# Thirteen unread products taken out of the last expert group of each layer

## The edit

The four calls of `unread` in `last_group` are deleted, in both layers (the function builds both) and in both branches. The function itself and its other calls stay. Everything else, the waits included, is the same.

```
@@ -1167,15 +1167,11 @@
                 expand(FAST, n, 0, part(3 * g))
                 up = views(3 * g + 1)
                 expand(FAST, n, 1, up[:1], ((up_landed, 16 * (l + 1)),))
-                unread(1, 6)
                 expand(FAST, n, 1, up, ((up_landed, 16 * (l + 1)), landing(l, 3 * g + 1)), 1)
-                unread(1, 2)
                 hidden_turned(FAST, n)
-                unread(1, 3)
                 pe.wait_ge(FAST.hid_c, n + 1)
                 pe.wait_ge(half_landed, 16 * (l + 1))
                 contract(FAST, 0, DHALF[place(l, 2 * PARTS - 2)])
-                unread(1, 2)
                 combine(FAST, n, 0, GT[g % 2], False)
                 w = part(PARTS - 1)[1]
                 contract_quarter(w, 0, 1).then_inc(left_done, 1)
```

## What the kernel has to compute

```
for e in range(N_EXPERTS):
    hid = jax.nn.silu(t @ w_gate[e]) * (t @ w_up[e])
    out = out + gates[:, e:e + 1] * (hid @ w_down[e]).astype(f32)
```

## Baseline

| | |
|---|---|
| median of 3 runs | 682.44 us (682.43, 682.44, 684.11) |
| the profiled execution's own time | 684.11 us |
| its span | 682.3 us |
| TensorE busy with products | 630.7 us (92%) |
| TensorE weight loads | 377.2 us (55%) |
| VectorE / ScalarE / GpSimd busy | 232.5 / 128.2 / 50.8 us |
| DMA moved | 234.00 MB, mean 343 GB/s |
| mean granted TensorE clock | 0.98 |

### Its profile

The page is one execution under the profiler, slowest core; times in us unless marked ns, Lnnn a source line. Parts: engine busy times, 40 slices in busy tenths (PEclk is TensorE's granted clock), DMA queues, the critical chain, the costliest instruction groups (busy, mean ns, idle before and its releaser), DMA issues.

```text
span 682.3 us, 11563 instructions
## 1 busy us (share of the span) xinstructions
PE 630.7 (92%) x5149; PEld 377.2 (55%) x5149; DVE 232.5 (34%) x490; ACT 128.2 (19%) x284; POOL 50.8 (7%) x73
## 2 busy tenths in 40 slices
PE   8999999999999996999799999999999998688677
PEld 6744876457565545545468645654755553444433
DVE  2136864155221211111065996331731221111102
ACT  2145763111000000000013213221221010000001
POOL 1134100000000000000030710010000000000000
PEclk9999999999999997999999999999999999789799
DMA  9910592949999999999992517979799999999996
GB/s 355 378 43 1 201 410 95 423 170 373 432 434 417 439 427 432 430 429 417 428 428 81 204 43 278 405 290 432 320 393 436 429 427 429 427 429 429 429 421 252
DMA packets 12550, 234.00 MB, mean 343 GB/s; under 512 B 1616, under 2 KB 3152, under 8 KB 3920
## 3 DMA queue, kind: packets, MB, share of 16 engines
q1 hardware_dynamic: 12080, 233.02, 81.4%
q10 hardware_dynamic: 416, 0.18, 0.1%
HBM read 232.15 MB, written 1.05 MB: 342 GB/s over the span
## 4 chain that ended last, share of the span: by engine, by line
PE 73%; DMA 22%; DVE 2%; issue 2%; ACT 1%; another core or an unknown queue 0%; SPq 0%; DVEq 0%
DMA mem<-in_experts 15%; PE ps L1060 11%; PE ps L715 8%; PE ps L1283 7%; DMA rows<-in_experts 7%; PE ps L809 6%; PE ps L1074 5%; PE ps L1100 5%; PE ps L896 4%; PE ps L1271 4%; PE ps L846 3%; PE ps L801 2%; PE ps L836 1%; PE ps L704 1%; PE ps L916 1%
## 5 line engine op out<-in xcount | busy, mean ns | idle before, releaser
L1060 PE MATMUL ps<-mem,hT 128*32 128x256 f32 x1792 | 108.5, 397 | 19.6 <-DMA mem<-in_experts 19.5
L1060 PEld LDWEIGHTS ps<-mem,hT 128*32 128x32 f32 x1792 | 58.9, 114 | 64.7 <-DMA mem<-in_experts 23.7
L2027 DVE TENSOR_TENSOR mem<-mem,ps 128x256 f32<-128x256 f32 x16 | 9.7, 608 | 182.2 <-ACT mem L1542 182.2
L809 PE MATMUL ps<-mem,rows 128*128 128x128 f32 x480 | 62.7, 289 | 6.0 <-issue 5.6
L809 PEld LDWEIGHTS ps<-mem,rows 128*128 128x128 f32 x480 | 58.4, 201 | 10.7 <-issue 8.3
L715 PE MATMUL ps<-mem,hT 128*128 128x512 f32 x128 | 57.5, 598 | 0.9 <-issue 0.9
L1100 PE MATMUL ps<-hT,mem 128*128 128x512 f32 x120 | 55.7, 606 | 0.3
L1074 PE MATMUL ps<-mem 128*32 128x512 f32 x368 | 42.0, 595 | 5.7 <-ACT mem L1546 5.1
L2022 DVE TENSOR_TENSOR hT<-ps,gn 128x512 f32<-128x512 f32 x32 | 22.1, 691 | 52.1 <-PE ps L801 33.0
L715 PEld LDWEIGHTS ps<-mem,hT 128*128 128x128 f32 x128 | 23.4, 190 | 28.1 <-issue 28.0
L1100 PEld LDWEIGHTS ps<-hT,mem 128*128 128x128 f32 x120 | 21.5, 189 | 30.0 <-issue 30.0
(11 more groups left out here) (360 smaller groups left out, 775.0 us busy)
## 6 DMA issues: line engine op xcount, KB each, us to landing
mem<-in_experts SPq DMA_DIRECT2D x33, 4096.0 KB, 30.0
mem<-in_experts SPq DMA_DIRECT2D x14, 2048.0 KB, 17.5
rows<-in_experts SPq DMA_DIRECT2D x6, 4096.0 KB, 32.1
mem<-in_gla_parts SPq DMA_DIRECT2D x3, 4096.0 KB, 13.7
rows<-in_experts SPq DMA_DIRECT2D x4, 2048.0 KB, 35.5
mem<-in_mla_o SPq DMA_DIRECT2D x1, 4096.0 KB, 29.9
mem<-in_gla_parts SPq DMA_DIRECT2D x2, 2048.0 KB, 46.4
mem<-in_mla_w_in SPq DMA_DIRECT2D x2, 1344.0 KB, 9.7
```

The costliest lines, as they stand in the source:

```text
L809: mm = pe.matmul(spot(k), rows[:, k * P:(k + 1) * P], Sg[:, i, :], start=first and k % HK == 0, stop=not first, skip_group_check=True)
L1060: mm = pe.matmul(ps[32 * j:32 * j + 32, 2, m * FE:(m + 1) * FE], xe[:, k, 32 * j:32 * j + 32], w[:, j, c * FE:(c + 1) * FE], start=k == 0 ...
```

## Expected

It took the chain of DMA landings and TensorE products to bound the kernel, with fillers holding the clock. Two falls, 2 x 1.67 = 3.3 us on the median 682.44, gave 685.8 us; range 682.3 to 689.3.

## Measured

Run time stayed within half a per cent, up by 0.47%.

The changed kernel takes 686.44 us (median of six runs, 685.53 to 687.96); the kernel before, on the same chip in the same session, 682.61 us (six runs, 682.19 to 684.32). The ratio is 1.0047, 95% interval 1.0033 to 1.0061: 3.8 us slower, where 3.3 were forecast.

What follows compares the result with a forecast made beforehand.

Steps and rivals of the forecast that it cites:

- At an unchanged clock the removal is worth 0.: Both last groups: none of the fillers' 3.85 us per layer lies on the path; at most 0.2 us gain in all.
- The fillers cover the clock, and its fall is the cost.: Last groups: without the first six fillers TensorE idles 2.98 us instead of 1.44, so the granted clock falls to half level.
- The 2.98 us wait makes it fall in both layers, the waits of 1.37, 1.25 and 0.79 us hold.: Before the second up-half: 2.98 us exceeds waits of 2.21 and 2.79 that fell; the others are under 2.01 that held.
- The second rival: Each last group: two falls, the second 0.45 us into the contraction; 2.2 us a layer, 686.8 us; chance 0.10.
- Price 1.67 us a group, by half level through the late up-half into the contraction.: Last group: half level of 6.9 us, contraction ends 1.76 us late, next products start at 677.08, not 675.41.
- One price for both groups.: Last groups of layers 0 and 1: the same 1.67 us taken in each, 3.3 us together.
- the first rival: Half level through the combine in one group, next products 5.0 us late; 689.1 us, in both 692.4; chance 0.17.
- Layer 0's delay is carried to the end.: Layer 0's end through the GLA mixer: layer 1's expert loads wait for those products; the 215 us between keep their length.
- The signs that it named.: Both layers: wait about 3.0 us, clock under 1.00 behind, late half 3 to 3.9 us, contraction starting after the ScalarE copy.
- the clock holds: At the 2.98 us wait before the second up-half the clock stays full; price 0, 682.4 us; chance 0.14.
- the kernel gets faster: Only the 0.2 us before the combine and its like, 682.2 us; chance of something faster 0.04.

Runs made afterwards that it cites:

- none executed with the code in its place: Against the kernel before: no filler executed in either last group, removed ones put in the unexecuted branch so executed code keeps its place; 686.54 us, ratio 1.0053.
- six and three in the same place: Against the kernel before: only six fillers in the long wait and three behind the transposes executed, code at its old place; 683.09 us, ratio 1.0006.
- Three alone: Against the kernel before: only the three fillers behind the transposes kept, in both layers, all others out; 685.77 us, ratio 1.0038.

## Afterwards

### Why the prediction was right in the time and only in part in the place

- *At an unchanged clock the removal is worth 0.* Right: where the clock stayed at full, the group length is 9.78 to 9.80 us with thirteen fillers, with nine and with 26 transposes.
- *The fillers cover the clock, and its fall is the cost.* Shown, and not only argued: none executed with the code in its place 686.54, six and three in the same place 683.09, and the lost time stands in products at half level.
- *The 2.98 us wait makes it fall in both layers, the waits of 1.37, 1.25 and 0.79 us hold.* This step held in layer 0 and failed in layer 1. In layer 0 it went as forecast: the clock fell in the late up-half, and half level lasted 6.8 us, into a contraction that started behind the ScalarE copy. In layer 1 the 2.98 us wait held, and the clock fell at the contraction, behind the waits that were to hold. The kept traces show both again: a wait of 2.96 to 2.98 us before the late up-half let the clock fall four times and held it three times; the pair of 1.36 and about 1.26 us with 0.44 us of transposes between, reached at full level, was followed by a fall in the contraction each of five times. With the long wait filled and the others bare the time was 686.43; with the others filled and the long wait bare 683.04. The step read the length of single waits, 2.01 us held and 2.21 not the earlier trace rows, as a line between them. There is no such line: in the changed kernel a wait of 2.22 us before the same instructions held,

```profile
576.31 3.66 PE L1060 MATMUL ps<-mem,hT 128*32 128x256 f32 x64 [2.22 <-DMA mem<-in_experts]
```

  and two shorter waits did not. What was thin before those falls was the whole stretch, 0.44 us of work in 3.1 us. The second rival had that place right, but the fall there did not need the earlier one that it assumed.
- *Price 1.67 us a group, by half level through the late up-half into the contraction.* The size held (1.29 and 1.49 us in the changed kernel's trace, 3.8 us in the medians against 3.3). In layer 0 the way is the forecast one, with a later fall (1.1 us into the late up-half, not 0.45): of the 0.95 us lost there and in the transposes all but 0.1 is hidden by the landing, and the contraction loses 1.36. Three alone shows the same way in layer 1, at 1.7 us. In the changed kernel's layer 1 the way is another: the contraction alone loses 1.70 us. In both layers only the last 0.2 us before the quarters hides any of it. That the two ways cost about the same is luck.
- *One price for both groups.* Executions differ: a group without fillers cost 1.1 to 3.3 us (group lengths 10.93 to 13.06), and the changed kernel's runs spread over 2.4 us. Contraction and combine both at half, as in the first rival, came about behind a second fall (676.10 with 3.75 us) and cost 3.3 us, not that rival's 5.0.
- *Layer 0's delay is carried to the end.* The chain agrees, 215.1 us in both. The run that should have tested it, without fillers in layer 0 alone, was spoilt by the place of its code, but the traces taken together bear it out: layer 0's quarters start anywhere from 341.07 to 346.05 us, and layer 1's late up-half follows them by 322.25 to 322.87 us in all fourteen.
- *The signs that it named.* The 3.0 us wait came in both layers, and so did a clock under 1.00 behind it. The late up-half took 2.63 and 1.93 us, not 3 to 3.9, and the contraction started behind the ScalarE copy in layer 0 only.
- The rivals that the clock holds and that the kernel gets faster did not come about. None of the rivals had the place of the code in it; in the changed kernel it happened to cost nothing.

### What to carry to other kernels

In a stage that waits for weights, look at how thinly a whole stretch is filled, several short waits taken together, and at what stands behind it. Half level that was over before the contraction, which waits for a transfer anyway, cost 0.06 to 0.70 us here; half level that reached into the contraction or fell in it cost 1.0 to 3.3 us. Profile more than one execution or group: the same wait came out both ways. Where an experiment adds or removes instructions in a program with branches, keep the executed code at its place (fill up in code that is not executed), or the place of the code is measured along with the edit.

### What the runs showed of the hardware that was not expected

- Taking 12 and 20 products out ahead of the executed branches of layer 0 and layer 1, none of them ever executed, cost 3.8 us (ratio 1.0048, 1.0029 to 1.0067): TensorE stopped a second time for 3.76 and 3.47 us shortly behind the branch, in "issue". The profile has a DMA queue of kind "instruction" (queue 8, packets of 16 KB). In this run one such packet starts at 264.99 us and TensorE goes on at 267.33. In the other four traces with a second piece behind layer 0's branch a packet likewise starts 2.3 to 2.5 us before TensorE goes on; in the kernel before, one starts at 265.19 without a stop. That TensorE waited there for its own instructions fits, but no run tests it.
- Transposes held the granted clock like products of the same time: 683.33 us with 26 of them for thirteen products. The Trainium skill, "TensorE: Matmul & The Clock Gate", Part 4: PE-mode transpose, says that transposes do not count as busy in the same way and that full rate does not engage for them; in this kernel the measurement decides against it. The slow transposes at the kernel's start show the level they ran at, not that they can't hold the other: in the changed kernel's execution the same sixteen took 1.10 and 1.09 us, 137 ns each. (That they ran at half level at the start is read from their length alone; the windows print a granted clock of 1.00 there.)
